# Sample masks of a retention stage: from two GpSimd products a head to small ScalarE copies

### What is the reference?

```python
def step(s, inp):
    qc, kc, vc = inp
    scores = jnp.einsum('bihd,bjhd->bhij', qc, kc) * dmask[None]
    o = (jnp.einsum('bhij,bjhe->bihe', scores, vc)
         + jnp.einsum('bihd,bhde->bihe', qc, s) * q_decay[None, :, :, None])
    s_new = (s * chunk_decay[None, :, None, None]
             + jnp.einsum('bjhd,bjhe->bhde', kc * k_decay[None, :, :, None], vc))
    return s_new, o
```

### Which lines change?

GpSimd's two products go, and GpSimd clears the array of masked queries once. ScalarE copies each head's queries to the 8 columns of each sample in that array (two copies), copies the keys once to `k_s`, and makes the masked keys two samples a step, as row-scaled copies into two small buffers used in turn. The eight semaphores of the key activations become one.

```diff
-        qmk = bf(place(1024), 1024).rearrange("p (b i) -> p b i", b=16)
-        kmk = bf(place(1024), 1024).rearrange("p (b d) -> p b d", b=16)
+        qmk_flat = bf(place(1024), 1024)
+        qmk = qmk_flat.rearrange("p (b i) -> p b i", b=16)
+        k_s = bf(place(64), 64)
+        kmk = [bf(place(128), 128).rearrange("p (q d) -> p q d", q=2) for _ in range(2)]
...
-                        if hf == 0 and fb == 0:
-                            t.wait_ge(*xk_in[i][0])
+                        if hf == 0 and fb == 0 and i == 0:
+                            t.wait_ge(*xk_in[NPRE - 1])
...
-                        t.wait_ge(*b_pool["qmk", h])
+                        t.wait_ge(*qm_act[h])
...
-                    if bp == 0:
-                        t.wait_ge(*b_pool["kmk", h])
+                    t.wait_ge(*km_act[h, bp])
                     p = ring_ds.take(t, "ds", it, (b_dve, ("s0",) + it))
                     for q in range(2):
-                        x = t.matmul(p[:, q * 256:(q + 1) * 256], kmk[:, bp * 2 + q, :], v_s, start=True, stop=True)
+                        x = t.matmul(p[:, q * 256:(q + 1) * 256], kmk[bp % 2][:, q, :], v_s, start=True, stop=True)
...
                     copy(qkT[j % 4], bank("qkT", *it).bitcast(BF16)[:, 0:256].rearrange("p (j d) -> p j d", j=2)).then_inc(*qkT_act(*it))
+                    if it[1] == NOWN:
+
+                        h = it[0]
+                        a.wait_ge(*qkT_act[it])
+                        if h:
+                            a.wait_ge(*o_mm[h - 1, NOWN])
+                        else:
+                            a.wait_ge(*b_pool["qz"])
+                        qs = qkT[j % 4][:, 0, :].rearrange("p (b i) -> p b i", b=16)
+                        copy(qmk_flat[:, 0:2040].rearrange("p (b z) -> p b z", b=15)[:, :, 0:8], qs[:, 0:15, :])
+                        copy(qmk_flat[:, 2040:2048], qs[:, 15, :]).then_inc(*qm_act(h))
...
+                it = ds_item(step + 1)
+                if it:
+                    h, bp = it
+                    if bp == 0:
+                        a.wait_ge(*b_dve["rot", h, NOWN])
+                        if h:
+                            a.wait_ge(*km_act[h - 1, 7])
+                        copy(k_s, qk_b[nth(h, NOWN) % 5][:, 1, :]).then_inc(*km_act("k", h))
+                        a.wait_ge(*km_act["k", h])
+                    if h or bp >= 2:
+                        a.wait_ge(*ds_mm[(h, bp - 2) if bp >= 2 else (h - 1, 6 + bp)])
+                    for q in range(2):
+                        b = bp * 2 + q
+                        x = a.activation(kmk[bp % 2][:, q, :], k_s, AF.Copy, scale=rowmask[:, b:b + 1])
+                    x.then_inc(*km_act(h, bp))
...
-                        v.wait_ge(*b_pool["kmk", h])
+                        v.wait_ge(*km_act["k", h])
...
-                g.dma_start(out=xk[i], in_=x_pre[i]).then_inc(*xk_in[i](0))
+                g.dma_start(out=xk[i], in_=x_pre[i]).then_inc(*xk_in(i))
...
+            g.memset(qmk_flat, 0.0).then_inc(*b_pool("qz"))
...
-                if it and it[1] == NOWN:
-                    h, j = it[0], nth(*it)
-                    g.wait_ge(*b_dve["rot", h, NOWN])
-                    if h:
-                        g.wait_ge(*ds_mm[h - 1, 7])
-                    g.tensor_tensor(kmk, qk_b[j % 5][:, 1:2, :].to_broadcast([128, 16, 128]),
-                                    rowmask.unsqueeze(2).to_broadcast([128, 16, 128]), ALU.mult).then_inc(*b_pool("kmk", h))
...
-                it = item(step, 1)
-                if it and it[1] == NOWN:
-                    h, j = it[0], nth(*it)
-                    g.wait_ge(*qkT_act[it])
-                    if h:
-                        g.wait_ge(*o_mm[h - 1, NOWN])
-                    g.tensor_tensor(qmk, qkT[j % 4][:, 0:1, :].to_broadcast([128, 16, 128]), blockmask, ALU.mult).then_inc(*b_pool("qmk", h))
```

More of the change, by code:

```diff
@@ L257, in build_program @@
         xp_in, xo_in = landing("xp", NPRE), landing("xo", NT)
-        wkp0_in, wkp1_in, xk_in, kp_in = landing("wkpa", 4), sig("wkpb_in", 16), landing("xk", NPRE), sig("kp_in", 16)
+        wkp0_in, wkp1_in, xk_in, kp_in = landing("wkpa", 4), sig("wkpb_in", 16), sig("xk_in", 16), sig("kp_in", 16)
         k0_mm, kf0_ev, rot0, g0_mm, g0_ev, sp_mm, t0_up = (
@@ L267, in build_program @@
         b_dve, b_pool = sig("b_dve"), sig("b_pool")
+        km_act, qm_act = sig("km_act"), sig("qm_act")
         wv_in, atab_in, wu_in = sig("wv_in", 16), sig("atab_in", 16), landing("wu", 2)
@@ L727, in act_program @@
                     if it[1] == 3:
-                        a.wait_ge(*b_pool["qmk", it[0]])
+                        a.wait_ge(*qm_act[it[0]])
                     copy(qkT[j % 4], bank("qkT", *it).bitcast(BF16)[:, 0:256].rearrange("p (j d) -> p j d", j=2)).then_inc(*qkT_act(*it))
+                    if it[1] == NOWN:
[8 more added lines that the diff above has]
+                        copy(qmk_flat[:, 2040:2048], qs[:, 15, :]).then_inc(*qm_act(h))
                 it = item(step, 3)
```

### Where does the old version spend its time?

One profiled execution on the slowest core, in us unless ns is written; L12 is line 12 of the kernel. 1 busy time (PEld: TensorE's weight loads), 2 busy tenths in 40 slices (PEclk: granted clock), 3 DMA queues, 4 the chain that ended last, 5 costly groups with the idle time before them and its releaser, 6 DMA issues.

```text
span 2931.6 us, 43075 instructions; the slowest of 8 cores (2905.2 to 2931.6 us)
## 1 busy us (share of the span) xinstructions
PE 2679.6 (91%) x16048; PEld 1409.8 (48%) x16048; DVE 920.8 (31%) x1900; ACT 505.1 (17%) x1015; POOL 416.2 (14%) x509
## 2 busy tenths in 40 slices
PE   6998999989498679999999988799999999999994
PEld 2465656654254435545555534345455445545542
DVE  2155555555213312222222239301211211121147
ACT  1332223221114401111111105300000000000002
POOL 2022111123210011111111003200100000010005
PEclk9999999999799889999999989899999999999997
DMA  9875444436893363334444282441543163154323
GB/s 165 169 144 121 118 118 118 103 80 138 140 175 59 73 103 58 61 69 72 73 73 73 59 172 65 88 84 27 103 78 58 33 116 61 29 103 78 58 40 129
DMA packets 71160, 269.93 MB, mean 92 GB/s; under 512 B 7984, under 2 KB 10032, under 8 KB 60848
## 3 DMA queue, kind: packets, MB, share of 16 engines
q0 software_dynamic: 54864, 201.45, 40.4%
q1 hardware_dynamic: 16096, 65.74, 6.5%
HBM read 438.70 MB, written 29.88 MB: 160 GB/s over the span
## 4 chain that ended last, share of the span: by engine, by line
PE 77%; DMA 9%; DVE 6%; issue 5%; ACT 2%; POOL 2%; DVEq 0%; another core or an unknown queue 0%; POOLq 0%; ACTq 0%; SPq 0%
PE ps L648 23%; PE ps L605 21%; PE ps L657 10%; PE ps L426 8%; PE ps L396 3%; PE ps L370 2%; PE ps L380 2%; DMA arena<-ckT 2%; DMA arena<-w_out 2%; PE ps L625 2%; DMA arena<-w_mem 1%; PE ps L557 1%; DMA arena<-sgu_wT 1%; POOL arena L1228 1%; DMA arena<-xT_pre 1%
## 5 line engine op out<-in xcount | busy, mean ns | idle before, releaser
L648 PE MATMUL ps<-arena 128*128 128x512 bf16 (+1 forms) x4224 | 692.1, 327 | 20.4 <-DVE arena L1089 12.4
L605 PE MATMUL ps<-arena 128*128 128x512 bf16 (+1 forms) x3840 | 629.2, 326 | 22.9 <-DMA arena<-w_mix 22.2
L648 PEld LDWEIGHTS ps<-arena 128*128 128x128 bf16 x4224 | 355.3, 98 | 357.0 <-issue 27.2
L605 PEld LDWEIGHTS ps<-arena 128*128 128x128 bf16 x3840 | 322.8, 98 | 329.4 <-issue 28.8
L657 PE MATMUL ps<-arena 128*128 128x512 bf16 x1584 | 342.5, 379 | 0.0
L1158 DVE TENSOR_TENSOR arena<-arena,ps 128x512 bf16<-128x512 f32 x132 | 73.1, 554 | 623.7 <-PE ps L648 613.1
L426 PE MATMUL ps<-arena 128*128 128x512 bf16 x1152 | 260.4, 379 | 0.0
L657 PEld LDWEIGHTS ps<-arena 128*128 128x128 bf16 x1584 | 154.8, 98 | 186.0
L858 ACT ACTIVATE arena<-ps 128x512 f32<-128x512 f32 x132 | 64.7, 491 | 875.3 <-PE ps L648 875.3
L426 PEld LDWEIGHTS ps<-arena 128*128 128x128 bf16 x1152 | 112.6, 98 | 120.6
L819 ACT ACTIVATE arena<-ps 128x512 f32<-128x512 f32 (+1 forms) x144 | 70.7, 491 | 551.6 <-PE ps L605 550.5
(11 more groups left out here) (154 smaller groups left out, 2192.1 us busy)
## 6 DMA issues: line engine op xcount, KB each, us to landing
arena<-w_gu POOLq DMA_DIRECT2D x88, 512.0 KB, 8.2
arena<-w_mix POOLq DMA_DIRECT2D x160, 256.0 KB, 8.9
arena<-w_ret POOLq DMA_DIRECT2D x8, 3072.0 KB, 26.3
arena<-w_fd POOLq DMA_DIRECT2D x16, 1152.0 KB, 10.5
arena<-state SPq DMA_DIRECT2D x16, 1024.0 KB, 5.5
st_s<-arena SPq DMA_DIRECT2D x16, 1024.0 KB, 11.3
arena<-w_mem POOLq DMA_DIRECT2D x4, 2048.0 KB, 34.9
arena<-ckT POOLq DMA_DIRECT2D x16, 512.0 KB, 16.1
```

What stands on the lines that cost most here:

```text
L605: x = t.matmul(over(p, gi) if src is xT else p[:, 0:n], w[:, k % 8, :], toks(src, k, gi), start=k == 0, stop=k == nk - 1)
L648: x = t.matmul(p[:, 0:n], wgu[(2 * c + q) % 6][:, k, :], mT[:, k, o:o + n], start=k == 0, stop=k == 15)
```

### How long did it take before?

| | |
|---|---|
| time, median of 3 runs (lowest to highest) | 2937.53 us (2930.99 to 2938.34) |
| profiled execution: its time | 2933.26 us |
| its span, slowest core (all cores) | 2931.6 us (2905.2 to 2931.6) |
| PE busy over the span | 2679.6 us, 91% |
| DVE / ACT / POOL busy over the span | 31% / 17% / 14% |
| retention, 147 to 654 us: PE / DVE / ACT / POOL busy | 471.77 / 282.07 / 146.79 / 104.73 us |
| key mask L1212, query mask L1228, each 8 times | 3.607 us, 4.056 us (median) |

### What was expected?

The prediction took TensorE as full in nearly every retention step, so only its waits give time back: 20.8 us plus 6 x 1.5 us, 30 us in all, to 2908 us, range 2897 to 2925.

### Did it help?

New time over old: 0.9887, so faster.

| | before | after |
|---|---|---|
| time, median | 2936.92 us | 2905.71 us |
| ratio after to before (95% interval) | | 0.9887 (0.9856 to 0.9918) |
| span of the profiled execution | 2931.6 us | 2902.9 us |
| sixteen-matmul projection (L396, after L399), sum over 72 tiles | 147.0 us | 137.5 us |
| ACT busy, retention | 146.79 of 507 us | 189.71 of 478 us |

Executions in which a die ran at a lower clock are left out of every ratio here; the medians are over all runs.

A forecast was written before the change was run, and what follows sets the result against it.

The forecast's parts named there:

- 20.8 us of waits: Retention stage: TensorE stands 2.81 us for the score mask, one wait per head, 20.8 us over eight heads, removed.
- six half-speed projection batches: Retention, after the pause: sixteen projection matmuls take 3.27 instead of 1.75 us in six of eight heads; 6 x 1.5 us removed.
- eight pauses: Retention: one TensorE wait for the score mask in each of eight heads, 20.8 us together.
- the way to the other side: Retention: added ScalarE copies make transposed queries about 0.6 us late in 72 steps; about 2950 us; chance of slower 0.03.
- added copies: ScalarE, retention: query, key and row-scaled copies add under 7.4 us a head, at step ends where ScalarE waits anyway.
- The single semaphore for the key activations: Key activations: one semaphore should cost under 2 us, since TensorE shows no wait on them before.
- order alone: GpSimd, retention: reciprocal deviation queued behind the query mask (4.05 us); VectorE stands 4.88 us for it, TensorE then 2.81 us.

### Why was the prediction right?

**The main cause.** GpSimd's query mask, one product of 4.06 us a head, held VectorE, and VectorE then held TensorE for 2.8 us in seven heads; the change takes it off GpSimd. With that mask alone given back to GpSimd, and the rest of the change kept, the kernel took 2935.99 us, 0.9999 of before (0.9982 to 1.0017); with the key mask alone given back it took 2900.76 us, 0.9872 (0.9834 to 0.991). The moved key masks bring nothing that these runs can see.

**The sum.** The prediction took 20.8 us of waits and six half-speed projection batches of 1.5 us, 30 us in all, to 2908 us; 2905.71 us were measured. In the trace the waits for the score mask in the retention went from 19.7 us to none, and the projections from 147.0 to 137.5 us: 29.2 us, against 29.1 us by which the stage ended earlier. One detail was off: the prediction counted eight pauses, and there were seven. The eighth wait, 1.1 us in the drain after the last head, stayed.

**The half-speed batch.** The prediction counted the slow projection behind a pause as part of the pause's price. After a pause of 2.8 us TensorE's granted clock (the share of full speed in the profile's rows) was 0.55 on average over the stretch from 549.0 to 552.8 us of the kernel before, nearly the lower of the two levels (1.2 GHz), and full from 555 to 585 us. With both masks left on GpSimd and only the order of its program changed, TensorE's pauses at the same place were 1.2 us, the granted clock behind one of them (531.8 to 534.5 us) was 1.00, and the projections came to 137.5 us. So that term goes when the pause gets shorter and needs no cure of its own. It did not follow every long pause: of the seven, six had a slow batch. In the second head the pause was 2.81 us too, and the granted clock behind it (226.5 to 229 us) was 1.00; why is open.

**ScalarE, the way to the other side.** A slower kernel was to come from the added copies, if they made the transposed queries late for TensorE. The prediction put the added copies below 7.4 us a head and held that they fall where ScalarE stands idle. ScalarE's busy time in the stage rose by 42.9 us (189.71 less 146.79), 5.4 us a head, and TensorE's wait for the transposed queries in the stage stayed at 13.1 us in 14 waits (13.2 before). ScalarE was idle 343.5 us of the stage behind TensorE's projections before, and 281.6 us of that were still idle after.

**The single semaphore for the key activations.** The prediction allowed up to 2 us for waiting on eight transfers at once. No TensorE wait on them appears before 180 us, as none did before; the prediction's bound of 2 us was ample.

**The step that was incomplete.** The prediction explained the pause by order alone: the reciprocal deviation stands behind the mask on GpSimd. By the waits that is the larger part, 11.4 of 19.7 us, and not all. With both masks left on GpSimd and the deviation only issued ahead of the query mask, the kernel took 2912.89 us, 0.9937 (0.9901 to 0.9974), and 8.3 us of waits in the retention remained. There VectorE's gain product (the normalised tile times the gain), with both operands in SBUF, took 3.83 us instead of 0.48 us while the mask ran. With the mask in four pieces besides, it took 0.92 us, and the kernel 2901.57 us, 0.9885 (0.9858 to 0.9912). In the kernel before, this second hold was hidden, since VectorE stood for the deviation until the mask had ended. The forecast survived because the change removes the mask itself, and with it both holds; the reason given would have overrated a mere change of order by the 8.3 us that stayed. The SBUF hold was not an argument of the prediction, though the trace before had one case to read: in the first head the rotation's last sum, with both operands in SBUF, took 2.42 us instead of 0.42 us under the same mask.

### What carries over to other kernels?

When a short operation that others need is queued behind a long one on an in-order engine, try the order first: here a moved block and a product cut into four gave the same time as moving the work to another engine. Removing one wait can lay open a second one behind it with the same cause, so look at the trace again for operations that got longer, not only for waits. And count a pause of TensorE with the slow matmuls that follow it: here 19.7 us of pauses brought 9.5 us more.

### What did the runs show of the hardware?

In these runs a VectorE operation with two SBUF operands did not run beside a GpSimd product on SBUF: it took 3.83 us instead of 0.48 us under a product of 128 x 2048 and 0.92 us under products of 128 x 512, while operations of the same size with an operand in PSUM took their usual 0.40 and 0.41 us beside the four pieces. Under both it ended 0.28 us after the GpSimd instruction that it had met. The Trainium skill, page "SBUF — State Buffer", section "SBUF: two separate sides", says that VectorE and GpSimd share one pair of ports by an exclusive lock held for a whole instruction, which a VectorE operation with two SBUF inputs needs against a GpSimd operation that reads SBUF. The traces here agree in both points, the two operands and the whole instruction (3.83 us against 0.92 us).

Cutting the product cost GpSimd little: 4.85 us for four pieces against 4.06 us for one. Not all of that is the price of more instructions (duration in ns, lowest, median and highest, of the 32 pieces):

```profile
L1235 POOL TENSOR_TENSOR arena<-arena x32: 1147/1155/1339, 159.6 to 586.7; 128x512 bf16<-128x512 bf16 x32
```

In the seven heads after the first, the first and the last piece took 1.15 us, and the second and third, each behind a piece that had held a VectorE operation, 1.33 us. In the first head only one piece stood so, and it alone took 1.33 us. This suggests that VectorE's operation holds GpSimd in turn, by 0.18 us; no run tests it by itself. Without these two delays the four pieces would take about 4.5 us, which leaves an estimate of 0.14 us for each of the three added instructions.
